# One level product for both directions, gates behind the levels, scores ahead of transposes, four context heads per step

### Which function is being tuned?

```python
def step(state, inp):                        # HGRN2 mixer, once in each direction
    qc, kc, vc, lfc = inp
    b = jnp.cumsum(lfc, axis=-2)             # decay, summed along the tokens
    o_inter = jnp.einsum('bhtk,bhkv->bhtv', qc * jnp.exp(b), state)
    diff = b[..., :, None, :] - b[..., None, :, :]
    decay = jnp.exp(jnp.where(lower, diff, -jnp.inf))
    scores = jnp.einsum('bhtk,bhsk,bhtsk->bhts', qc, kc, decay)
    ...
o_lat = gla_chunk_scan(forward) + flip(gla_chunk_scan(backward))
out = rmsnorm(o) * norm_g * silu(gz)         # gz: the gates, one more projection

def attend(q, k, v):                         # attention, 8 heads on 2 kv heads
    s = jnp.einsum('bkgqd,bkld->bkgql', q, k).astype(F32) * (B_HD ** -0.5)
    p = jax.nn.softmax(s, axis=-1)
    return jnp.einsum('bkgql,bkld->bkgqd', p, v)
# context queries read 256 context keys, latent queries all 512 keys
```

### Which lines change?

- The two directions share a level: one pair of operands `lvq`, `lvk`, in which each half of the tile carries the decay of the direction that it serves, and one symmetric mask. 15 steps become 8. The logarithm of the key is folded into `kg` (now `cum - log k`) ahead of the levels, so the exponential of a gap gives the weighed key at once. A step has four half subtractions, two exponentials and one whole multiplication instead of two, one and two halves. The keys for the diagonal lie in `kk`.
- The state operand of the keys is one exponential of `kg`; its multiplication goes.
- The `gz` units leave `schedule` and run behind the last level; ScalarE evacuates them after the root of the attention norms. The squares for those norms are taken in two instructions behind the levels.
- `scores(i + 2)` is issued ahead of `turn_probs(i)`.
- A context step takes two `j` (four heads), so 16 attention steps become 12 in layer 0; layer 1 keeps 8.
- In layer 0 VectorE waits for the stored modulation rows ahead of the first gap (their buffer becomes an operand), and ScalarE waits for `y_cleared` ahead of the first keys; before, ScalarE and VectorE waited for them later.

```diff
-        order = [..., "ada10", "ada11", "gz", "bq", "bkv"]
+        order = [..., "ada10", "ada11", "bq", "bkv", "gz"]
...
+        kk = [area(48, 56)..., area(72, 80)...]
+        lvk = [wlv[0], area(72, 80).rearrange("p (h t) -> p h t", h=HEADS)]
+        lvq = [wlv[1], area(92, 100).rearrange("p (h t) -> p h t", h=HEADS)]
...
-            return [("gz", tiles_of(L)), ("bq", tiles_of(L)), ("bkv", list(range(NT)))]
+            return [("bq", tiles_of(L)), ("bkv", list(range(NT)))]
...
+        def attention_steps(L):
+            steps = []
+            for t in tiles_of(L):
+                n = 2 if t < LAT0 else 1
+                steps += [(t, tuple(range(j, j + n))) for j in range(0, GROUP, n)]
+            return steps
...
-            steps = [("step", j) for j in range(1 + 2 * LEVELS)]
+            steps = [("step", j) for j in range(1 + LEVELS)]
...
@@ TensorE
                 def level_scores(j):
                     pe.wait_ge(*level_ready.at(L, j + 1))
+                    if j:
+                        pe.wait_ge(*level_exp.at(L, 2 * j))
                     before = level_bank_before(L, j)
                     if before is not None:
                         pe.wait_ge(*level_kept.at(L, before + 1))
...
+                for t in tiles:
+                    natural_unit("gz", t)
...
-                pe.wait_ge(*state_operands_ready.at(L, 2))
+                pe.wait_ge(*state_exp.at(L, 2))
                 pe.wait_ge(*projection_evacuated.at(L, g))
-                pe.wait_ge(*level_kept.at(L, 1 + 2 * LEVELS))
+                pe.wait_ge(*level_kept.at(L, 1 + LEVELS))
                 turn_keys(0)
...
                 for i in range(len(steps)):
-                    turn_probs(i)
                     if i + 2 < len(steps):
                         scores(i + 2)
+                    turn_probs(i)
                     if i:
                         attend(i - 1)
...
@@ ScalarE
+                    if L == 0 and d == 0:
+                        act.wait_ge(y_cleared, 16)
...
+                        for m, w in enumerate((lvq[j % 2], lvk[j % 2])):
+                            act.wait_ge(*level_gap.at(L, 2 * j - 1 + m))
+                            w = w[:, :, q0:TOKENS]
+                            act.activation(w, w, ACT.Exp).then_inc(level_exp.sem, 1)
+                act.wait_ge(*level_scored.at(L, 1 + LEVELS))
+                act.wait_ge(*projection_evacuated.at(L, g))
+                act.activation(sqk, bkv[:, :, 0:P], ACT.Square)
+                act.activation(sqq[:, tiles[0]:NT, :], bq[:, tiles[0]:NT, :], ACT.Square).then_inc(qk_squared.sem, 1)
...
-                    act.activation(wlv[d], wlv[d], ACT.Exp)
+                    act.activation(kg[d], kg[d], ACT.Exp).then_inc(state_exp.sem, 1)
...
+                for t in tiles:
+                    unit("gz", t)
+                act.wait_ge(*qk_ready.at(L, 1))
                 for u in range(len(UPDATES)):
...
@@ VectorE
+                    if L:
+                        for m in range(HEADS):
+                            n = d * HEADS + m
+                            ins = dve.scalar_tensor_tensor(kg[d][:, m, :], cum[d][:, m, :], lbac[:, 1, n:n + 1],
+                                                           kg[d][:, m, :], ALU.subtract, ALU.subtract)
+                    else:
+                        link(dve.tensor_tensor(kg[d], cum[d], kg[d], ALU.subtract))
...
                 def gap(j):
...
+                    dve.tensor_tensor(q_[:, 0], bb[:, 0], rb_, ALU.subtract)
+                    dve.tensor_tensor(q_[:, 1], bf[:, 1], rf, ALU.subtract).then_inc(level_gap.sem, 1)
+                    dve.tensor_tensor(k_[:, 0], rf, halves(kg[0], half)[:, 0], ALU.subtract)
+                    dve.tensor_tensor(k_[:, 1], rb_, halves(kg[1], half)[:, 1], ALU.subtract).then_inc(level_gap.sem, 1)
...
                 def weigh(j):
-                    dve.wait_ge(*level_exp.at(L, j))
-                    dve.tensor_tensor(w[:, d], w[:, d], k[:, d], ALU.mult)
-                    dve.tensor_tensor(w[:, 1 - d], w[:, 1 - d], q[:, 1 - d], ALU.mult).then_inc(level_ready.sem, 1)
+                    w = lvq[j % 2][:, :, q0:TOKENS]
+                    dve.wait_ge(*level_exp.at(L, 2 * j - 1))
+                    dve.tensor_tensor(w, w, qf[:, :, q0:TOKENS], ALU.mult).then_inc(level_ready.sem, 1)
...
+                if L == 0:
+                    dve.wait_ge(*mod_stored.at(0, 128))
...
                 for d in range(2):
-                    dve.wait_ge(*state_exp.at(L, d + 1))
-                    dve.tensor_tensor(kg[d], kg[d], wlv[d], ALU.mult).then_inc(state_operands_ready.sem, 1)
-                for d in range(2):
+                    dve.wait_ge(*state_decay.at(L, d + 1))
                     w = cum[d][:, :, q0:TOKENS]
                     dve.tensor_tensor(w, w, qf[:, :, q0:TOKENS], ALU.mult).then_inc(state_operands_ready.sem, 1)
```

More of the change, by code:

```diff
@@ L96, in level_masks @@
 def level_masks():
-    m = np.zeros((P, 2, LEVELS, P), np.float32)
+    m = np.zeros((P, LEVELS, P), np.float32)
     i = np.arange(P)
@@ L103, in level_masks @@
         second = (i // half) % 2 == 1
[L104 to L107, removed]
+        m[:, lv] = same & (second[:, None] != second[None, :])
+    return m.reshape(P, LEVELS * P)
 class Signal:
@@ L138, in plan_loads @@
         order = ["ada0", "ada1", "ada2", "ada3", "ff", "ada4", "ada5", "fb", "ada6", "ada7", "q", "ada8", "ada9", "i",
-                 "ada10", "ada11", "gz", "bq", "bkv"]
+                 "ada10", "ada11", "bq", "bkv", "gz"]
     else:
-        order = ["ff", "fb", "q", "i", "gz", "bq", "bkv"]
+        order = ["ff", "fb", "q", "i", "bq", "bkv", "gz"]
     names = [(n, i % MIX_SLOTS) for i, n in enumerate(order)]
@@ L193, in program @@
         cst = sb("cst", [P, C_N])
-        msk = sb("msk", [P, 2, LEVELS, P], U8)
+        msk = sb("msk", [P, LEVELS, P], U8)
         stat = sb("stat", [P, 5, 4, NT])
@@ L347, in program @@
             "probs_ready", "probs_turned", "probs_copied", "attended"))
-        attn_ready, merge_gate_done = signal["attn_ready"], signal["merge_gate_done"]
+        attn_ready, merge_gate_done, qk_squared = (signal[n] for n in ("attn_ready", "merge_gate_done", "qk_squared"))
         merge_sigmoid, branch_done, merged, residual_done = (signal[n] for n in (
@@ L390, in tk, with last_step @@
             return slice(tile * P, (tile + 1) * P)
+        def attention_steps(L):
[4 more added lines that the diff above has]
+            return steps
+        def last_step(L, t):
+            return max(i for i, s in enumerate(attention_steps(L)) if s[0] == t)
         def sections(L):
-            return [("gz", tiles_of(L)), ("bq", tiles_of(L)), ("bkv", list(range(NT)))]
+            return [("bq", tiles_of(L)), ("bkv", list(range(NT)))]
         def release(L, name):
@@ L399, in release @@
             ends = {"ff": 4, "fb": 8, "q": 12, "i": 12 + NT}
-            ends["gz"] = ends["i"] + nt
-            ends["bq"] = ends["gz"] + nt
+            ends["bq"] = ends["i"] + nt
             ends["bkv"] = ends["bq"] + NT
+            ends["gz"] = ends["bkv"] + nt
             if name.startswith("ada"):
@@ L420, in level_bank @@
                 return -LAT0 * (j % 2)
-            return NT if j == 2 * LEVELS - 1 else 0
+            return 0
         def level_bank_before(L, j):
@@ L703, in _ @@
                 pe.wait_ge(*state_kept.at(L, len(UPDATES)))
[L704 removed]
+                pe.wait_ge(*state_operands_ready.at(L, 2))
                 pe.wait_ge(*qk_ready.at(L, 1))
@@ L719, in _ @@
                     mix(t)
-                steps = [(t, j) for t in tiles for j in range(GROUP)]
-                keys = [(LAT0 if t < LAT0 else NT) for t, _ in steps]
+                steps = attention_steps(L)
                 def scores(i):
-                    t, j = steps[i]
+                    t, js = steps[i]
+                    nk = NT * P // len(js)
                     if i >= 2:
                         pe.wait_ge(*probs_ready.at(L, i - 1))
[L729 to L732, removed]
+                    for m, j in enumerate(js):
+                        for kv in range(B_KV):
+                            own = slice(kv * HD, (kv + 1) * HD)
+                            ins = mm(ps[:, 4 + 2 * (i % 2) + kv, m * nk:(m + 1) * nk], qT[own, j, tk(t)], kT[own, 0:nk],
+                                     True, True)
                     ins.then_inc(scores_done.sem, 1)
@@ L739, in turn_probs @@
                     for kv in range(B_KV):
-                        for kc in range(keys[i]):
+                        for kc in range(NT):
                             ins = pe.transpose(ps[:, kv, tk(kc)], probs[:, i % 2, kv, tk(kc)], ident)
@@ L744, in attend @@
                 def attend(i):
-                    t, j = steps[i]
+                    t, js = steps[i]
+                    nkc = NT // len(js)
+                    k = tiles.index(t)
                     pe.wait_ge(*probs_copied.at(L, i + 1))
```

(103 more changed lines are left out.)

52 lines of the change are left out of this document (22 added, 30 removed).

### What did one profiled run look like?

How to read it: one execution, slowest core, us unless ns; L and a number is a source line. 1 busy time by engine, 2 the same in 40 slices (tenths; PEclk the granted TensorE clock), 3 DMA queues, 4 the chain that set the end, 5 groups by cost and what they waited for, 6 DMA issues and landing times.

```text
span 2271.8 us, 22791 instructions
## 1 busy us (share of the span) xinstructions
PE 1806.1 (79%) x8934; PEld 899.7 (40%) x8934; DVE 584.7 (26%) x1060; ACT 382.2 (17%) x628; POOL 134.8 (6%) x229
## 2 busy tenths in 40 slices
PE   2999973799998778778877489946995888888884
PEld 1445663444446323223332145634863222222221
DVE  1305677410124300001010333584114000000002
ACT  1322225420001000000000235235101000000001
POOL 1000000000001100000000100000001000000000
PEclk8999997799998899899999789979996999999997
DMA  8953210033067999999999821310633999999993
GB/s 308 285 183 135 74 38 19 1 126 108 0 221 280 365 407 413 408 410 414 411 412 414 308 81 56 112 37 19 216 129 126 409 420 419 418 414 418 417 415 155
DMA packets 117089, 568.17 MB, mean 250 GB/s; under 512 B 14720, under 2 KB 17024, under 8 KB 84256
## 3 DMA queue, kind: packets, MB, share of 16 engines
q1 hardware_dynamic: 95040, 517.27, 57.5%
q0 software_dynamic: 13504, 36.33, 5.1%
q10 hardware_dynamic: 8480, 13.64, 1.6%
HBM read 552.42 MB, written 21.07 MB: 252 GB/s over the span
## 4 chain that ended last, share of the span: by engine, by line
PE 51%; DMA 31%; DVE 11%; ACT 3%; issue 2%; SPq 1%; POOL 0%; DVEq 0%; POOLq 0%; ACTq 0%
PE ps L566 49%; DMA ring<-in_w_up 29%; PE ps L741 1%; DVE scr L1311 1%; DVE mxs L1420 1%; DMA ring<-in_w_ada 1%; DVE scr L1430 1%; DVE scr L1209 1%; DVE scr L1211 1%; SPq L538 1%; DVE scr L1290 0%; DMA scr<-expert_outputs,scr 0%; DVE scr L1378 0%; DVE scr L1334 0%; DVE scr L1622 0%
## 5 line engine op out<-in xcount | busy, mean ns | idle before, releaser
L566 PE MATMUL ps<-ring,scr 128*32 128x512 f32 (+2 forms) x2240 | 593.1, 650 | 135.4 <-DMA ring<-in_w_up 132.3
L566 PE MATMUL ps<-scr 128*128 128x128 f32 (+6 forms) x2408 | 415.8, 443 | 79.3 <-DVE scr L1595 38.3
L566 PEld LDWEIGHTS ps<-ring,scr 128*32 128x32 f32 (+2 forms) x2240 | 188.1, 140 | 535.4 <-issue 475.9
L566 PE MATMUL ps<-xT,ring 128*128 128x512 f32 (+1 forms) x896 | 325.8, 521 | 6.8 <-ACT scr L985 4.6
L566 PEld LDWEIGHTS ps<-scr 128*128 128x128 f32 (+3 forms) x2408 | 212.6, 164 | 239.7 <-issue 175.7
L1591 DVE TENSOR_TENSOR scr<-scr,ps 128x256 f32<-128x256 f32 x64 | 27.0, 422 | 884.9 <-ACT scr L1116 884.9
L566 PEld LDWEIGHTS ps<-xT,ring 128*128 128x128 f32 x896 | 171.8, 192 | 153.0 <-issue 141.5
L566 PE MATMUL ps<-ring,xT 128*128 128x512 f32 (+1 forms) x448 | 168.6, 532 | 2.9 <-DVE scr L1221 2.9
L1116 ACT ACTIVATE scr<-ps 128x256 f32<-128x256 f32 x64 | 24.5, 383 | 651.5 <-PE ps L566 651.5
L566 PEld LDWEIGHTS ps<-ring,xT 128*128 128x128 f32 x448 | 83.7, 190 | 76.6 <-issue 70.5
L1120 ACT COPY scr<-ps 128x512 f32<-128x512 f32 x64 | 37.4, 585 | 349.2 <-PE ps L566 349.2
(11 more groups left out here) (225 smaller groups left out, 1095.5 us busy)
## 6 DMA issues: line engine op xcount, KB each, us to landing
scr<-in_w_down SPq DMA_DIRECT2D x64, 2048.0 KB, 23.0
ring<-in_w_gate SPq DMA_DIRECT2D x64, 2048.0 KB, 18.1
ring<-in_w_up SPq DMA_DIRECT2D x64, 2048.0 KB, 23.0
ring<-in_w_ada SPq DMA_DIRECT2D x24, 2048.0 KB, 12.9
ring<-in_w_in SPq DMA_DIRECT2D x20, 2048.0 KB, 9.2
scr<-mod_rows POOLq DMA_DIRECT2D x24, 512.0 KB, 5.9
ring<-in_w_out SPq DMA_DIRECT2D x4, 2048.0 KB, 11.6
expert_outputs<-scr ACTq DMA_DIRECT2D x64, 128.0 KB, 8.3
```

Of the source, the lines that this page charges most:

```text
L566: return pe.matmul(o, a, b, start=first, stop=last)
```

### How long did it take before?

| What | Before |
|---|---|
| Time, median of three runs | 2279.23 us |
| The profiled execution: time, span | 2273.72 us, 2271.8 us |
| TensorE busy, VectorE busy, ScalarE busy | 1806.1, 584.7, 382.2 us |
| Granted clock of TensorE, mean | 0.906 |
| Layer 0: units and level steps, from the first unit to the last `keep` | 196.32 to 343.26 us |
| Layer 0: projection, one unit of 512 columns (four took 27.73 us) | 6.93 us |
| Layer 0: VectorE reaches the first state | 370.78 us |
| Layer 0: attention steps, 8 of context tiles, one every | 3.79 us |
| Layer 0: attention steps, 8 of latent tiles, one every | 4.47 us |
| Layer 0: one latent step's transposes, its scores | 1.09, 1.08 us |
| Layer 1: level steps after the units, one every | 3.63 us |
| Layer 1: last `keep` ends | 1507.10 us |
| Layer 1: VectorE between last `keep` and first key transposes | 20.1 us |

### What happened to the run time?

Faster: a run takes 5.7% less time than it did.

The kernel after took 2149.24 us (median of four runs, 2141.44 to 2154.43), the kernel before beside it 2278.55 us. The ratio is 0.9432, 95% interval 0.9397 to 0.9467: 129 us less. The profiled execution of the kernel after took 2145.39 us, span 2143.6 us.

What follows compares the result with a forecast made beforehand. Bound in both mixers by level steps tied between TensorE and VectorE, then VectorE alone, then the attention's cycle. Savings of 58 + 41 + 16 + 15 = 130 us gave 2150 us, range 2128 to 2175.

Steps and rivals of the forecast that it cites:

- Layer 0, levels and first state: Layer 0's mixer: eight level steps of about 11.1 us, first state near 313 instead of 371, 58 us saved.
- Layer 1: 41 us forecast to the first key transposes: Layer 1's mixer: last keep near 1470, not 1507; keys turn near 1486 instead of 1527.20, 41 us saved.
- Attention: 31 us forecast: Attention of both layers: 8 us saved in each by issuing scores ahead, plus 15 us from the context steps.
- TensorE's own sum: Attention, latent step: with scores ahead, TensorE's work of some 3.4 us binds instead of the cycle of 4.48 us.
- The context steps: Attention: eight context steps of 3.79 us become four of about 3.5, 15 us saved.
- The way to end slower: Denser TensorE stretches drop to 1.2 GHz, doubling some 190 us of work, about 2340 us; 2% chance of slower.

### Why was the prediction right?

**The main cause.** Sharing one level product between the directions cut 15 steps to 8, and the steps were what set the time. In the kernel before, TensorE worked without a pause through the first eight products of layer 0, one unit and one product every 10.44 us, and then waited for VectorE ahead of six of the other seven; in the kernel after it waits ahead of six of the eight, and three of these waits are shorter than 2.3 us. With the new attention and the gates behind the levels, but the 15 steps kept, the kernel took 2235.53 us; with the 8 shared steps 2149.24 us. That is 86.3 of the 129 us. It holds also what comes with sharing and was not timed by itself: the multiplication that the state operand no longer needs (4.4 us of VectorE in layer 0), the squares taken in two instructions, and a wait for the modulation rows of 5.2 us on the other side. The traces leave little for these: 57.2 us of the difference lie between the first unit and the last keep of layer 0 and 24.4 in layer 1. With the gates left ahead of the levels, sharing was worth 80.4 us (2242.41 with the new attention alone, 2162.04 with shared levels added). Either way it is the largest part.

**What each part brought.** Added one after another: the new attention 35.6 us, the gates behind 6.9, the shared level 86.3. The gates are worth 12.8 us when they are moved last. The traces put the change into layer 0: with 15 steps moving them cost 1.2 us there, as the late steps slowed, and with 8 it saved 5.8, because the units no longer all fit between steps and four short ones are left behind the last. In layer 1 it saved 9.4 and 6.8 us.

**Layer 0, levels and first state: 58 us forecast, 51.0 measured** (370.78 to 319.81). The mechanism held: a step waits for the keep before it, which grew by two half subtractions. The forecast had 11.1 us for a step, and steps with a product of 3.8 us measured 11.1, 11.5 and 11.1. Eight such steps from its start at 202 would end at 291 and not at the 285 it wrote; but the last has no gap ahead of it and took 7.1 us (277.78 to 284.88), so 285 was not far from its own terms. Two terms were small. VectorE waited 5.22 us for the stored modulation rows and began the first gap at 204.92 us, not 202. And I priced the product at 3.83 us throughout; two late ones, each after TensorE had idled 3.8 us, took 5.15 and 5.44 us, at a granted clock of 0.72 around the second. A third, after the same idle time, took 3.81. In two other executions of the same levels all three were slow, 5.3 to 6.8 us, and the three together took 2.5 and 5.4 us more. The last keep ended at 291.2 instead of 285 us. From there it went as forecast: the gate units, 27.6 us, ended at 316.1, VectorE's operands at 314.3, so the gates bound the first state by some 2 us and were otherwise hidden.

**Layer 1: 41 us forecast to the first key transposes, 40.3 measured, counted from the first unit (206.1 to 165.8 us).** The forecast had 37 to the last keep and 4 behind it; it was 33.3 and 7.0. Of the shortfall 2.2 us lie ahead of the levels, where the same 128 instructions of projection took 57.43 us at a granted clock of 0.96, and 55.20 at 1.00 in the kernel before. TensorE stayed packed to within 10.8 us of the last keep, against 28.1 before, and the last step was 4.8 us, 4.9 forecast. The gates, 13.9 us, ran under VectorE's norms. Behind the key transposes 2.3 us were lost again, so that the attention began 38.0 us sooner.

**Attention: 31 us forecast, 36.6 measured.** The forecast left 3.4 us a step as TensorE's own sum; the trace has 3.1. With the old order alone put back the kernel after took 2177.78 us, 28.5 more, and latent steps took 4.46 us again at a granted clock of 0.90, with 0.91 in the kernel after, so there the order did it and not the clock. The context steps were given 15 us of gain, though eight of 3.79 less four of 3.5 is 16; their stretch went from 28.6 to 11.6 us, 17.0 less, 2.9 us a step. Three things share it, and what each is worth depends on the others. With the order put back the stretch took 19.4 us, with eight unpaired steps 16.3, and then the latent steps took 2.1 us less, so that the pairing, added last, is worth 2.5 us of the whole attention. The third is the clock, which the forecast did not have in this stretch: it read 3.79 us as the price of a step, but the kernel before ran these steps at a granted clock of 0.50, the level of 1.2 GHz. There the transposes of a step took 1.11 us that took 0.66 at the higher level; an estimate from such rows is that 1 us of each step, some 7 us over the eight, was the clock. No run parts it from the rest. That this stretch came out near its forecast is in part luck.

**The sum.** 130 us were forecast and 129 measured because a shortfall of 10 us ahead of the attention (7.0 in layer 0 and 3.0 in layer 1) was met by 5.6 us more in the attention and some 3 us behind the mixers in the profiled execution. The last is no effect of the change that the runs show: behind layer 1's mixers, where their code is the same, the seven profiled kernels took 677.5 to 680.9 us, and the kernel after had the shortest. That the errors cancel to 1 us is luck; the mechanism and the size of the largest term are not.

**The way to end slower.** The forecast named the lower clock in the denser stretches, for about 2340 us. The traces show the opposite: in the gate units after the levels, 27 us in which TensorE did not pause, the granted clock was 1.00, and the mean over the execution went from 0.906 to 0.912. The clock was lower where TensorE paused between short products.

### What carries over to other kernels?

Where two engines hand a tile back and forth in steps, count the steps before the work in them: a step of 11.1 to 12.7 us in place of 8.8, but 8 times instead of 15, won 80 us here. Independent work put behind such a loop is hidden only if something there leaves the engine idle, and moving it is worth little (7 us here) if the loop then waits for the other engine where the work had been. Read at which clock a price was taken before carrying it into a sum. In a software pipeline, issue what the slow engine can start on ahead of what must wait for it; that one swapped pair of calls was worth 28.5 us.

### What did the runs show of the hardware?

TensorE's pauses changed the price of one and the same instruction group. The level product of layer 0 took 3.73 to 3.83 us at a granted clock of 1.00. The seven products that came after pauses of 5.0 us, in three kernels, took 5.4 to 6.4 us; two of them lie in stretches of 7 us at 0.59 and 0.65, between the two levels of 1.2 and 2.4 GHz. Of nine products after pauses of 3.8 us eight took 5.15 to 6.77 us and one 3.81. After pauses of 2.4 us and less none was slower than 3.83. Between the two the pauses don't sort the prices: after 3.2 us three took 5.44 us each, after 3.6 us one took 3.84 and two 5.47. The fastest and the slowest after 3.8 us, in the kernel after and in the one with eight context steps:

```profile
277.78 3.81 PE L580 MATMUL ps<-scr 128*128 128x128 f32 x32 [3.82 <-DVE scr L1347]
...
252.95 6.77 PE L580 MATMUL ps<-scr 128*128 128x128 f32 x32 [3.83 <-DVE scr L1338]
```

So the length of the pause alone does not tell the price, and one execution is not enough to read it from: the levels with the same code took 93.8, 96.5 and 99.4 us. It is also why taking the gate units, 27.7 us of TensorE's work, out of the loop of 15 steps did not shorten it: 151.0 us, against 146.9 and 149.9 in two executions with them inside. In the steps left without a unit the pause was 5.0 us where it had been 1.5, and the product behind it took 5.4 us or more instead of 3.8. The Trainium skill, "TensorE: Matmul & The Clock Gate", section "HAM oscillation — how this bites in real kernels", describes this pattern for a kernel whose bursts of matmuls are parted by waits: each burst starts at the lower clock again. The traces here agree after each of the seven pauses of 5.0 us, and not after every one of 3.8 us; the wait here is for VectorE and not for a DMA.
